# Moving half of a top-128 selection's rounds into the attention, and a gate computation behind the delta tiles

## The chip, the cores and the metric

The kernel runs on one core of a Trainium2 chip. The metric is the device time of one execution in microseconds. Engines are named as the profile names them: PE (TensorE, matrix products), DVE (VectorE), ACT (ScalarE), POOL (GpSimd), SP (SyncE, which issues the weight loads).

## The reference, cut to what matters

The whole model is two mixer-and-MLP layers, then two hybrid layers; only the hybrid layers are touched. 528 tokens (16 meta tokens and 512 real ones), width 1024. In each hybrid layer:

```
n = rms_norm(h)
proj = n @ w_in      # delta q, k, v, z; rates a, b; attention q (4 heads), k, v; index q (8 heads), k, w
g    = -exp(a_log) * softplus(a + dt_bias)        # the decay logarithms, softplus by log1p
score = einsum(relu(iq . ik), iw)                 # index scores, 512 x 512, causal in blocks of 64
sel   = top_k(score, 128)                         # 128 keys of each query
o_b   = softmax attention over the meta keys and the selected keys
o_a   = gated delta rule over chunks, with g and beta = sigmoid(b)
h = h + (sigmoid(n @ w_gate) * branches) @ w_out
h = h + conv_gated_mlp(rms_norm(h))
```

## The kernel before, in words

The residual stream lies transposed in SBUF, as 8 tiles of 128 channels by 528 tokens (`x`). A weight matrix is streamed in pieces of 1024 x 128. SP loads a piece, ACT rounds it to its high part (`w_hi`, L1317), POOL computes the low part (`w_lo`, L631, four instructions a piece), and PE multiplies: three products of high and low parts, 8 row blocks, two halves of the tokens, 48 matmuls a piece into one of two pairs of PSUM banks (`product`, L659). DVE then takes the result out of PSUM and scales it (`full()` and one `tensor_tensor`, semaphore `taken`). PE may start a piece only when the piece two before it has been taken. The order of each engine is written out by hand, and engines meet through semaphores alone, so an instruction that waits holds all that stands behind it on its engine.

In a hybrid layer (`layer`, twice) the pieces come in this order: the narrow ones (rates, index k), four of index q, twelve of the delta q, k, v (with convolution taps on DVE, `delta_taps`), attention k (`attn_k`), attention q (`attn_q`, 4), attention v, four gates (`gate_tile`), and then fillers that PE works on between the small products of the attention and of the delta units (`fill`, L1071).

Beside these takes DVE has:

- `decay_logs`: the decay logarithms, 18 small instructions of 20 values a partition, each waiting for the one before. It stands between the takes of the second and third index q tile. PE reads its result only at L1003, before the attention.
- `add_scores`: the index scores, of three query groups j = 1, 2, 3 with 256, 384 and 512 keys. (Group 0 has 128 keys and needs no selection.) They lie in `score[:, j-1, :]`.
- the top-128 selection: 16 rounds. A round takes each row's eight largest values (`dve.max`, `top_eight`) and overwrites them with a mark (`dve.match_replace`, `mark_eight`); the hardware shows the latter as a value load and a replacement. One `top_round` does this for the three groups, all maxima first. After 16 rounds `selection` turns marks into a bias for the attention's logits (`selb`): marked keys get 0, the others -1e30.
- rotations (`rope`), with products by a turning matrix on PE (`turn`, L944) that wait for `rope_done` of the tile before; and `inverse_root`, a reciprocal.

ACT squares `attn_k` behind its take, and PE sums the squares over rows (L887) before the second attention q piece is multiplied; the root of that sum scales `attn_k` at the end of its rotation (L2440).

In `attention(l, filler)` the four query groups follow each other: logits on PE, bias and maximum on DVE (`shift`), exponentials on ACT, `normalise` on DVE, turned probabilities and values on PE. Behind group j's last `normalise` DVE runs `prepare(u, l)`, the decay matrices and staged blocks of one unit of the delta rule: unit 0 ahead of the groups, units 1, 2, 4 behind groups 0, 1, 2, and unit 3 behind group 1 as well (`NEXT_UNIT`, `EARLY`). In it DVE writes differences, waits for ACT's exponential (`udt_exp`, L1809) and goes on. Then comes the take of a gate filler (`filler`, L2475). The bias of group 3 is first read in group 3's `shift`.

`x` is saved to memory ahead of the first gate tile (`x_saved`), and its eight tiles are then filled by the gates; tile 7 is written last, by the filler of group 3.

Of the kernel before, what the change touches and what calls it, by code (L numbers as in the profile page):

```python
# [22 lines left out]
P = 128  # L23
# [44 lines left out]
TURN_BANKS = (2, 0)  # L68
TAIL = 24 + TOP_GATES + len(FILLERS)
# [219 lines left out]
def build(nc, stream, xt, vec1, vec2, const1, const2, dist, lru_w, meta, saved_x, out):  # L289
# [93 lines left out]
    score = Area(nc, W + 2 * TILES4, end).take("index_score", [P, 3, SEQ])  # L383
    rest = Area(nc, W + 3 * TILES4, end)
# [1601 lines left out]
    def _(dve):  # L1986
# [3 lines left out]
        def step(i):  # L1990

            i.then_inc(dve_seq, c.made(dve_seq))
            return c.mine()
# [390 lines left out]
        def layer(l):  # L2384
# [127 lines left out]
            decay_logs()  # L2512
# [24 lines left out]
            delta_taps(11)  # L2537
            whole_tile(bk[:, :])
# [9 lines left out]
            top_round(latest)  # L2548
            whole_tile(bq[:, 3, :])
            rope(bq[:, 1, :], "a", False)  # L2550
            top_round(latest)
            top_round(latest)
            whole_tile(bv[:, :])
            rope(bq[:, 2, :], "a", False)
            top_round(latest)
            top_round(latest)
# [3 lines left out]
            top_round(latest)  # L2560
# [3 lines left out]
            top_round(latest)  # L2564
            top_round(latest)
# [3 lines left out]
            top_eight(latest)  # L2569
            gate_tile(3)  # L2570
            mark_eight(latest)
# [19 lines left out]
            attention(l, filler)  # L2591
# [97 lines left out]
        def top_round(latest):  # L2689

            top_eight(latest)
            mark_eight(latest)

        def top_eight(latest):

            for j in range(1, 4):
                s = score[:, j - 1, 0:P * (j + 1)]
                dve.wait_ge(*latest[j])
                latest[j] = step(dve.max(best[:, j - 1, :], s))

        def mark_eight(latest):

            for j in range(1, 4):
                s = score[:, j - 1, 0:P * (j + 1)]
                dve.wait_ge(*latest[j])
                latest[j] = step(dve.match_replace(s, best[:, j - 1, :], s, MARK))

# [4 lines left out]
        def selection(latest):  # L2712
            for j in range(1, 4):
                o = SEL_AT[j]
                step(dve.memset(selb[:, o:o + META], 0.0))
                dve.wait_ge(*latest[j])
                step(dve.tensor_scalar(selb[:, o + META:SEL_AT[j + 1]], score[:, j - 1, 0:P * (j + 1)], MARK, -BIG,
                                       ALU.not_equal, ALU.mult))
            dve.wait_ge(*c.mine())

# [11 lines left out]
        def prepare(u, l):  # L2732
# [4 lines left out]
            for h in range(A_HEADS):  # L2737

                i = dve.tensor_scalar(d[:, h, :], aux[:, 3, P * h:P * h + P], gt[:, 3, 4 * u + h:4 * u + h + 1], 0.0,
                                      ALU.subtract, ALU.min)  # L2740
                s = udt if h == A_HEADS - 1 else dve_seq
                i.then_inc(s, c.made(s))
            dve.wait_ge(udt_exp, c.next(udt_exp))
# [119 lines left out]
        def attention(l, filler):  # L2863
# [39 lines left out]
            for j in range(4):  # L2903
                if j:
                    dve.wait_ge(bt_full, c.next(bt_full, j + 1))
                for h in range(B_HEADS):
                    if h == TAKEN_BEFORE[j]:
                        filler(*ATTN_FILLERS[2 * j])
                    shift(j, h)
                    if h:  # L2910
                        normalise(j, h - 1)
                if TAKEN_BEFORE[j] == B_HEADS:
                    filler(*ATTN_FILLERS[2 * j])
                normalise(j, B_HEADS - 1)
                if j < 3:
                    prepare(NEXT_UNIT[j], l)
                    filler(*ATTN_FILLERS[2 * j + 1])
                if j + 1 in EARLY:
                    prepare(EARLY[j + 1], l)
# [129 lines left out]
```

## Time and profile before

| | |
|---|---|
| device time, median of 3 runs | 2867.77 us (2863.85 to 2867.82) |
| the profiled execution | 2867.53 us, span in the profile 2865.7 us |
| granted PE clock over the span | 0.996 of full |
| busy: PE, DVE, ACT, POOL | 2817.6, 1459.9, 1003.9, 1376.9 us |

The times in the profile run from the span's start. A matmul's end is modelled, and an engine's idle time is told beside the instruction that ends it, with what released it. The two hybrid layers begin at about 1105 and 1992 us.

### The profile page before, as it was taken

Reading aid. Unit: us, or ns where it says so; the run is one execution under the profiler, and the core shown is the slowest. Engines: PE = TensorE matmul, PEld = TensorE weight load, DVE = VectorE, ACT = ScalarE, POOL = GpSimd, SP = SyncE. Lnnn points to the kernel's source line nnn. Section 1 sums busy time; section 2 is a strip of 40 time slices with the busy share of each in tenths; the row PEclk is TensorE's granted clock in tenths of the full one; section 3 lists DMA queues with packets and bytes.
Section 4 is the critical chain, followed back from the end, with each engine's and each line's share of the span. In section 5 each row is a group of like instructions: output and inputs, shape, how many; then the busy total and the mean of one; then the engine's idle time right before and its main releaser. Section 6 shows DMA issues by size and latency. Waiting matters only on the chain.

```text
span 2865.7 us, 43924 instructions
## 1 busy us (share of the span) xinstructions
PE 2817.6 (98%) x17620; PEld 2478.3 (86%) x17620; DVE 1459.9 (51%) x2401; ACT 1003.9 (35%) x1497; POOL 1376.9 (48%) x1748
## 2 busy tenths in 40 slices
PE   9989999999999999999999999999999999999999
PEld 6768888877788888998899999999988899999887
DVE  8955322267532227896544544234788645444241
ACT  4453222255422224443343322223453335322221
POOL 6426554555654556442215555456543215555554
PEclk9999999999999999999999999999999999999999
DMA  5103332322332334323414223323322423332332
GB/s 188 59 25 103 101 96 89 100 97 76 96 96 92 95 101 125 98 74 93 109 57 142 88 89 92 94 86 93 112 81 67 106 82 116 97 103 89 100 92 74
DMA packets 122375, 270.05 MB, mean 94 GB/s; under 512 B 22608, under 2 KB 56784, under 8 KB 121936
## 3 DMA queue, kind: packets, MB, share of 16 engines
q1 hardware_dynamic: 73104, 246.05, 27.3%
q10 hardware_dynamic: 49088, 21.35, 2.8%
q8 instruction: 140, 2.29, 0.3%
q14 instruction: 43, 0.35, 0.0%
HBM read 249.30 MB, written 18.06 MB: 93 GB/s over the span
## 4 chain that ended last, share of the span: by engine, by line
issue 46%; POOL 37%; PE 16%; POOLq 1%; DVE 0%
POOL w_lo L631 37%; PE acc L659 15%; PE acc L1052 1%; PE aux L1052 1%; POOLq L628 0%; POOLq L625 0%; POOLq L631 0%; DVE x L2214 0%; PE aux L670 0%; PE aux L669 0%; POOLq L3041 0%
## 5 line engine op out<-in xcount | busy, mean ns | idle before, releaser
L631 POOL TENSOR_TENSOR w_lo<-w_raw,w_hi 128x256 fp32r<-128x256 f32 x1744 | 1376.7, 822 | 1472.5 <-ACT w_hi L1317 1471.9
L659 PE MATMUL acc<-n_hi,w_hi 128*128 128x264 f32 (+1 forms) x2824 | 756.8, 323 | 2.4 <-DVE index_k L2398 1.3
L659 PE MATMUL acc<-n_lo,w_hi 128*128 128x264 f32 (+1 forms) x2824 | 748.2, 320 | 0.0
L659 PE MATMUL acc<-n_hi,w_lo 128*128 128x264 f32 (+1 forms) x2824 | 746.1, 320 | 0.0
L1317 ACT ACTIVATE w_hi<-w_raw 128x1024 fp32r<-128x1024 f32 (+1 forms) x436 | 454.2, 1044 | 617.8 <-PE acc L659 561.8
L659 PEld LDWEIGHTS acc<-n_hi,w_hi 128*128 128x128 f32 x2824 | 470.5, 188 | 59.9 <-issue 15.0
L659 PEld LDWEIGHTS acc<-n_lo,w_hi 128*128 128x128 f32 x2824 | 467.3, 188 | 40.9 <-issue 2.6
L659 PEld LDWEIGHTS acc<-n_hi,w_lo 128*128 128x128 f32 x2824 | 467.3, 188 | 38.2
L2214 DVE TENSOR_TENSOR x<-x,acc 128x512 f32<-128x512 f32 (+1 forms) x144 | 99.7, 692 | 564.2 <-PE acc L659 519.3
L659 PE MATMUL acc<-hidden_lo,w_hi 128*128 128x512 f32 (+1 forms) x1040 | 343.3, 358 | 0.0
L659 PE MATMUL acc<-hidden_hi,w_lo 128*128 128x512 f32 (+1 forms) x1040 | 342.7, 357 | 0.0
L659 PE MATMUL acc<-hidden_hi,w_hi 128*128 128x512 f32 (+1 forms) x1040 | 342.7, 357 | 0.0
L659 PEld LDWEIGHTS acc<-hidden_lo,w_hi 128*128 128x128 f32 x1040 | 183.8, 188 | 31.0
L659 PEld LDWEIGHTS acc<-hidden_hi,w_hi 128*128 128x128 f32 x1040 | 183.5, 188 | 31.0
L659 PEld LDWEIGHTS acc<-hidden_hi,w_lo 128*128 128x128 f32 x1040 | 184.0, 188 | 30.0
L2375 DVE SCALAR_TENSOR_TENSOR unit_a<-acc,norm_scale 128x512 f32<-128x512 f32 x64 | 44.2, 691 | 196.8 <-PE acc L659 196.7
L1603 ACT ACTIVATE hidden_hi<-unit_b 128x512 fp32r<-128x512 f32 x64 | 40.5, 632 | 260.4 <-DVE unit_b L2380 260.4
L1071 PE MATMUL acc<-n_hi,w_hi 128*128 128x264 f32 x480 | 117.6, 326 | 4.7 <-DVE x L2475 2.7
L1774 ACT ACTIVATE squares<-unit_b 128x528 f32<-128x528 f32 x44 | 28.4, 646 | 261.8 <-DVE unit_b L2664 261.8
L2653 DVE TENSOR_TENSOR unit_a<-acc,norm_scale 128x528 f32<-128x528 f32 x44 | 31.1, 708 | 167.3 <-PE acc L659 167.2
L1071 PE MATMUL acc<-n_hi,w_lo 128*128 128x264 f32 x480 | 97.3, 284 | 0.0
L1071 PE MATMUL acc<-n_lo,w_hi 128*128 128x264 f32 x480 | 97.3, 284 | 0.0
(488 smaller groups left out, 3753.2 us busy)
## 6 DMA issues: line engine op xcount, KB each, us to landing
w_raw<-in_stream SPq DMA_DIRECT2D x420, 512.0 KB, 3.5
unit_blocks<-unit_scratch ACTq DMA_DIRECT2D x26, 256.0 KB, 3.9
w_raw<-in_stream SPq DMA_DIRECT2D x16, 384.0 KB, 3.0
unit_scratch<-unit_staged ACTq DMA_DIRECT2D x20, 256.0 KB, 2.8
saved_x<-x SPq DMA_DIRECT2D x2, 2112.0 KB, 10.0
x<-saved_x SPq DMA_DIRECT2D x16, 264.0 KB, 2.8
saved_gates<-root ACTq DMA_DIRECT2D x12, 264.0 KB, 2.1
unit_scratch<-unit_staged ACTq DMA_DIRECT2D x1, 2560.0 KB, 13.5
```

The source lines that it names most:

```text
L631: i = pool.tensor_tensor(wl[:, slot, s], raw[:, slot, s], wh[:, slot, s].bitcast(F32), ALU.subtract)
L659: last = pe.matmul(o, w[:, p % W_SLOTS, P * b:P * b + P], r, start=(b == 0 and i == 0), stop=(b == n - 1 and i == 2))
L1052: mm = pe.matmul(banks[:, 2 * g + s, 0:HALF], w[:, p % W_SLOTS, P * b:P * b + P], v[:, b, HALF * s:HALF * s + HALF], start=(b == 4 * g and ...
L1071: mm = pe.matmul(acc[:, s, 0:HALF], w[:, p % W_SLOTS, P * b:P * b + P], v[:, b, HALF * s:HALF * s + HALF], start=(b == 0 and i == 0), stop ...
L1317: act.activation(wh[:, q % W_SLOTS, 0:n], raw[:, q % RAW_SLOTS, 0:n], ACT.Copy)\
L1603: act.activation(hid_hi[:, q % 2, m, ROW], sb_[:, m % 2, 0:SEQ], ACT.Copy)\
L1774: act.activation(sqb[:, i % 2, :], sb_[:, i % 2, :], ACT.Silu).then_inc(csig, c.made(csig))
L2214: dve.tensor_tensor(xm, xm, a, ALU.add).then_inc(taken, c.made(taken))
L2375: dve.scalar_tensor_tensor(u, a, 0.0, scale[:, ROW], ALU.max, ALU.mult)\
L2653: dve.tensor_tensor(wide(ub[:, b, :]), a, wscale, ALU.mult).then_inc(taken, c.made(taken))
```

## The change

Three things move; nothing is added to or taken from what is computed.

1. `decay_logs()` goes from behind the second index q take to behind the taps of the last delta tile, ahead of the take of `attn_k`.
2. Group 3 takes only its first eight rounds before the attention (`top_round(latest, (1, 2))` leaves it out from then on). The eighth replacement writes the scores into tile 7 of `x` (`late_score`), since the old place is overwritten by the attention's output.
3. The other eight rounds of group 3 run in `attention`, from `LATE_ROUNDS`, (inside, behind) for groups 0, 1, 2: inside `prepare`, between the differences and the wait for ACT's exponential, 1, 2 and 0 rounds; behind `prepare`, ahead of the filler's take, 1, 2 and 2. `late_selection` follows the last.

```diff
--- before.py
+++ after.py
@@ -66,6 +66,7 @@
 EARLY, NEXT_UNIT = {2: 3}, (1, 2, 4)
 VALUE_FILL = [[3, 3, 2], [3, 2, 2, 1], [2, 2, 2, 1, 1], [2, 2, 1, 1, 2, 0]]
 TURN_BANKS = (2, 0)
+LATE_ROUNDS = [(1, 1), (2, 2), (0, 2)]
 TAIL = 24 + TOP_GATES + len(FILLERS)
 BRANCHES = TAIL + KEPT
 
@@ -381,6 +382,7 @@
     bq = Area(nc, W + TILES4, end).take("attn_q", [P, 4, T])
     ob = Area(nc, W + 2 * TILES4, end).take("attn_out", [P, 4, T])
     score = Area(nc, W + 2 * TILES4, end).take("index_score", [P, 3, SEQ])
+    late_score = x[:, KT - 1, 0:SEQ]
     rest = Area(nc, W + 3 * TILES4, end)
     ik = rest.take("index_k", [P, T])
     bk = rest.take("attn_k", [P, T])
@@ -2509,7 +2511,6 @@
             if l == 0:
                 x_normed(0)
                 x_normed(1)
-            decay_logs()
             whole_tile(iq[:, 2, :])
             inverse_root()
             whole_tile(iq[:, 3, :])
@@ -2535,6 +2536,7 @@
             delta_in(11)
             top_round(latest)
             delta_taps(11)
+            decay_logs()
             whole_tile(bk[:, :])
             for i in range(2):
                 top_round(latest)
@@ -2545,30 +2547,33 @@
             whole_tile(bq[:, 2, :])
             rope(bq[:, 0, :], "a", False)
             top_round(latest)
-            top_round(latest)
+            top_round(latest, (1, 2))
             whole_tile(bq[:, 3, :])
             rope(bq[:, 1, :], "a", False)
-            top_round(latest)
-            top_round(latest)
+            top_round(latest, (1, 2))
+            top_round(latest, (1, 2))
             whole_tile(bv[:, :])
             rope(bq[:, 2, :], "a", False)
-            top_round(latest)
-            top_round(latest)
+            top_round(latest, (1, 2))
+            top_round(latest, (1, 2))
             dve.wait_ge(x_saved, 16 * (l + 1))
             gate_tile(0)
             rope(bq[:, 3, :], "a", False)
-            top_round(latest)
+            top_eight(latest)
+            mark_eight(latest, (1, 2))
+            dve.wait_ge(*latest[3])
+            latest[3] = step(dve.match_replace(late_score, best[:, 2, :], score[:, 2, :], MARK))
             gate_tile(1)
             dve.wait_ge(droot_ready, c.next(droot_ready))
             scales_by_token()
-            top_round(latest)
-            top_round(latest)
+            top_round(latest, (1, 2))
+            top_round(latest, (1, 2))
             gate_tile(2)
             decay_sums()
             first_selection()
-            top_eight(latest)
+            top_eight(latest, (1, 2))
             gate_tile(3)
-            mark_eight(latest)
+            mark_eight(latest, (1, 2))
             selection(latest)
             dve.wait_ge(abe_out, c.next(abe_out))
             dve.wait_ge(*step(dve.tensor_tensor(gt[:, 7, :], gt[:, 0, :], gt[:, 6, :], ALU.mult)))
@@ -2588,7 +2593,7 @@
                 dve.tensor_tensor(wide(dz[:, m, :] if kind == "z" else rt[:, :]), a, wscale, ALU.mult)\
                     .then_inc(taken, c.made(taken))
 
-            attention(l, filler)
+            attention(l, filler, latest)
             step(dve.memset(decayed, 0.0))
             for s in range(UNITS + 1):
                 slot(s, filler)
@@ -2686,31 +2691,37 @@
             dve.wait_ge(iscore, c.at(iscore))
             return {j: step(dve.memset(score[0:64, j - 1, P * j + 64:P * j + P], -BIG)) for j in range(1, 4)}
 
-        def top_round(latest):
-
-            top_eight(latest)
-            mark_eight(latest)
-
-        def top_eight(latest):
-
-            for j in range(1, 4):
-                s = score[:, j - 1, 0:P * (j + 1)]
+        def top_round(latest, groups=(1, 2, 3)):
+
+            top_eight(latest, groups)
+            mark_eight(latest, groups)
+
+        def top_eight(latest, groups=(1, 2, 3)):
+
+            for j in groups:
                 dve.wait_ge(*latest[j])
-                latest[j] = step(dve.max(best[:, j - 1, :], s))
-
-        def mark_eight(latest):
-
-            for j in range(1, 4):
+                latest[j] = step(dve.max(best[:, j - 1, :], score[:, j - 1, 0:P * (j + 1)]))
+
+        def mark_eight(latest, groups):
+
+            for j in groups:
                 s = score[:, j - 1, 0:P * (j + 1)]
                 dve.wait_ge(*latest[j])
                 latest[j] = step(dve.match_replace(s, best[:, j - 1, :], s, MARK))
 
+        def late_rounds(latest, n):
+
+            for _ in range(n):
+                dve.wait_ge(*latest[3])
+                dve.wait_ge(*step(dve.max(best[:, 2, :], late_score)))
+                latest[3] = step(dve.match_replace(late_score, best[:, 2, :], late_score, MARK))
+
         def first_selection():
             step(dve.memset(selb[:, 0:META], 0.0))
             dve.wait_ge(*step(dve.tensor_copy(selb[:, META:SEL_AT[1]], const("ahead"))))
 
         def selection(latest):
-            for j in range(1, 4):
+            for j in range(1, 3):
                 o = SEL_AT[j]
                 step(dve.memset(selb[:, o:o + META], 0.0))
                 dve.wait_ge(*latest[j])
@@ -2718,6 +2729,13 @@
                                        ALU.not_equal, ALU.mult))
             dve.wait_ge(*c.mine())
 
+        def late_selection(latest):
+
+            o = SEL_AT[3]
+            step(dve.memset(selb[:, o:o + META], 0.0))
+            dve.wait_ge(*latest[3])
+            dve.wait_ge(*step(dve.tensor_scalar(selb[:, o + META:SEL_AT[4]], late_score, MARK, -BIG, ALU.not_equal, ALU.mult)))
+
         def per_head(a):
 
             return a.rearrange("p (o i) -> p o i", o=1).to_broadcast([P, A_HEADS, P])
@@ -2729,7 +2747,7 @@
         def by_head(bank):
             return bank.rearrange("p (h i) -> p h i", h=A_HEADS)
 
-        def prepare(u, l):
+        def prepare(u, l, latest=None, rounds=0):
 
             cs = slice(first(u), first(u) + (P if u else META))
             d, mt, qk = dt[u % 2], unit_out[:, u % 2, 0, :, :], unit_out[:, u % 2, 1, :, :]
@@ -2740,6 +2758,8 @@
                                       ALU.subtract, ALU.min)
                 s = udt if h == A_HEADS - 1 else dve_seq
                 i.then_inc(s, c.made(s))
+            if rounds:
+                late_rounds(latest, rounds)
             dve.wait_ge(udt_exp, c.next(udt_exp))
             dve.wait_ge(*step(dve.tensor_tensor(d, d, per_token(0, u), ALU.mult)))
             dve.wait_ge(ukq_full, c.next(ukq_full))
@@ -2860,7 +2880,7 @@
             if v >= 0:
                 scaled_out(v)
 
-        def attention(l, filler):
+        def attention(l, filler, latest):
             def shift(j, h):
                 w, o = META + P * (j + 1), SEL_AT[j]
                 dve.wait_ge(bs_full, c.next(bs_full))
@@ -2913,7 +2933,11 @@
                     filler(*ATTN_FILLERS[2 * j])
                 normalise(j, B_HEADS - 1)
                 if j < 3:
-                    prepare(NEXT_UNIT[j], l)
+                    inside, behind = LATE_ROUNDS[j]
+                    prepare(NEXT_UNIT[j], l, latest, inside)
+                    late_rounds(latest, behind)
+                    if j == 2:
+                        late_selection(latest)
                     filler(*ATTN_FILLERS[2 * j + 1])
                 if j + 1 in EARLY:
                     prepare(EARLY[j + 1], l)
```

## Rows read from the trace of the kernel before

**Rows 1.** The page's first part, PE's busy time and share.

```profile
PE 2817.6 (98%) x17620; PEld 2478.3 (86%) x17620; DVE 1459.9 (51%) x2401; ACT 1003.9 (35%) x1497; POOL 1376.9 (48%) x1748
```

**Rows 2.** The waits of PE: who for whom, us in total, times, longest.

```profile
PE aux L944 <- DVE attn_k L2440: 3.2, 2, 1.6
...
PE aux L1085 <- DVE unit_a L2739: 2.0, 2, 1.0
...
PE acc L1085 <- DVE x L2475: 0.8, 2, 0.5
...
PE aux L1257 <- DVE meta_probs L2901: 0.6, 2, 0.3
```

**Rows 3.** The timeline of DVE, layer 0: start, us, line, operation, [idle before].

```profile
1221.08 0.71 DVE L2445 TENSOR_TENSOR unit_a<-acc,norm_scale 128x528 f32<-128x528 f32 x1 [0.81 <-PE acc L659]
...
1235.76 0.69 DVE L2402 TENSOR_TENSOR attn_k<-acc,norm_scale 128x528 f32<-128x528 f32 x1
...
1254.28 0.71 DVE L2437 TENSOR_TENSOR attn_k<-attn_k,square_sum 128x528 f32<-128x528 f32 x1
...
1255.02 0.71 DVE L2440 TENSOR_TENSOR attn_k<-attn_k,root 128x528 f32<-128x528 f32 x1
...
1255.65 0.70 DVE L2402 TENSOR_TENSOR attn_q<-acc,norm_scale 128x528 f32<-128x528 f32 x1
```

**Rows 4.** The timeline of PE, layer 0, before the attention.

```profile
1239.72 1.05 PE L887 MATMUL aux<-unit_b,const 128*128 128x264 f32 x4
...
1255.78 1.16 PE L944 MATMUL aux<-attn_q,const 128*128 128x264 f32 x4 [1.60 <-DVE attn_k L2440]
```

**Rows 5.** The timeline of DVE, layer 1, around the decay logarithms.

```profile
2012.70 0.71 DVE L2402 TENSOR_TENSOR index_q<-acc,norm_scale 128x528 f32<-128x528 f32 x1 [4.78 <-PE acc L659]
...
2013.32 0.37 DVE L2229 TENSOR_SCALAR gates_by_token<-gates_by_token 128x20 f32<-128x20 f32 x1
...
2019.46 0.71 DVE L2402 TENSOR_TENSOR index_q<-acc,norm_scale 128x528 f32<-128x528 f32 x1
```

**Rows 6.** Line L2235: duration in ns, min/median/max.

```profile
L2235 DVE SCALAR_TENSOR_TENSOR gates_by_token<-gates_by_token x14: 178/179/686, 1133.5 to 2016.6; 128x20 f32<-128x20 f32 x14
```

**Rows 7.** The timeline of POOL, in both layers.

```profile
2015.83 2.83 POOL L631 TENSOR_TENSOR w_lo<-w_raw,w_hi 128x256 fp32r<-128x256 f32 x4 [1.47 <-ACT w_hi L1317]
...
1237.54 2.83 POOL L631 TENSOR_TENSOR w_lo<-w_raw,w_hi 128x256 fp32r<-128x256 f32 x4 [2.27 <-ACT w_hi L1317]
```

**Rows 8.** The timeline of ACT, layer 0.

```profile
1237.36 0.63 ACT L1625 ACTIVATE unit_b<-attn_k 128x528 f32<-128x528 f32 x1
```

**Rows 9.** The timeline of DVE, layer 1, the rotation of index_k.

```profile
2027.87 1.13 DVE L2437 TENSOR_TENSOR index_k<-index_k,unit_b 128x528 f32<-128x528 f32 x1
```

**Rows 10.** Line L2699, and the timeline of DVE in one top round.

```profile
L2699 DVE MAX8 best<-index_score x96: 386/540/679, 1226.1 to 2182.3; 128x8 f32<-128x256 f32 x32, 128x8 f32<-128x384 f32 x32, 128x8 f32<-128x512 f32 x32
...
1238.67 0.08 DVE L2706 MATCH_VALUE_LOAD index_score<-best,index_score 128x8 f32 x1
...
1239.33 1.47 DVE L2699 MAX8 best<-index_score 128x8 f32<-128x256 f32 x3
```

**Rows 11.** The timeline of DVE, layer 0, inside the attention.

```profile
1318.51 0.69 DVE L2744 TENSOR_TENSOR unit_a<-unit_a,gates_by_token 128x512 f32<-128x512 f32 x1 [2.82 <-ACT unit_a L1809]
...
1324.29 0.71 DVE L2475 TENSOR_TENSOR x<-acc,norm_scale 128x528 f32<-128x528 f32 x1 [1.74 <-PE acc L1071]
...
1338.66 0.69 DVE L2744 TENSOR_TENSOR unit_a<-unit_a,gates_by_token 128x512 f32<-128x512 f32 x1 [3.38 <-ACT unit_a L1809]
...
1345.72 0.71 DVE L2475 TENSOR_TENSOR x<-acc,norm_scale 128x528 f32<-128x528 f32 x1 [3.05 <-PE acc L1071]
...
1371.97 0.71 DVE L2475 TENSOR_TENSOR x<-acc,norm_scale 128x528 f32<-128x528 f32 x1 [5.10 <-PE acc L1071]
```

**Rows 12.** PE in mixer 0: its timeline, then a window (busy times, PEclk, DMA).

```profile
189.22 1.07 PE L769 MATMUL aux<-const,softmax 128*128 128x128 f32 x8 [2.79 <-ACT probs_t L1451]
...
190.00:194.00 4.00, 4.00 (x43) 3.83 (x43) 0.00 (x0) 2.77 (x3) 0.00 (x0) 0.57 0.00 0
```

## The prediction

> **What bounds the kernel now.** I read the page first, then the waits of PE, then the timelines of PE and DVE around the changed code in both layers. The page has PE busy for 98% of the span [rows 1]. PE's product of one weight piece sets the pace, and a change to DVE's order can move the time only where PE waits for DVE, now or afterwards. The waits of PE name few such places inside the two layers [rows 2]: 1.6 us before the rotation of the first attention query (L944, it waits for attn_k, L2440), 1.0 us before the queries of unit 0 (L1085, it waits for unit_a, L2739), 0.5 and 0.3 us where the first keys wait for the last gate tile (L2475), 0.3 us for the meta probabilities (L1257). All happen once a layer.
>
> The DVE timeline says which of them hang together. The last time before the attention that DVE sits idle for PE's product is at 1221.08 (0.81 us) [rows 3]. From there to the end of attn_k's rotation, 1255.02 + 0.71 = 1255.73, it runs without a gap: taps, memsets, six top rounds, the takes, a reciprocal, the rotation. PE starts the next rotation at 1255.78, after a wait of 1.60 us [rows 4]. So in this stretch DVE is the path, with no slack. From 1255.78 to about 1300 PE has no listed wait, although DVE is almost as full; the waits of 0.5 and 1.0 us are the end of that lag. Layer 1 repeats this 883 us later.
>
> **The change, part by part.** The sum is made against the profiled execution's own 2867.5 us (span 2865.7 and 1.8 around it); the median of the runs is 0.3 higher, so the sum stands for both.
>
> *Decay logarithms, old place.* They leave the spot between the second and third index_q tile. There, in layer 1, DVE had just waited 4.78 us for PE [rows 5], so nothing on the path goes away. In layer 0 DVE is full there, but no wait of PE is named between the logarithms and the end of the index scores, and DVE again idles for PE before 1221.08: lateness saved earlier is not carried past that idle. I count 0; the bounds are 0 and 0.2 us.
>
> *Decay logarithms, new place.* They stand behind the taps of delta tile 11, ahead of the take of attn_k at 1235.76 [rows 3], inside the gapless stretch. Everything queued behind them on DVE goes later: the take of attn_k, four rounds, two takes, the reciprocal, the rotation PE waits for. The six rounds before that rotation are still complete. So their full duration D lands on PE. There are 18 small dependent instructions. In layer 1 they took 2019.46 - 2013.32 = 6.14 us [rows 5]. The same form takes 0.18 us or up to 0.69 us [rows 6], long ones falling where POOL is busy. In layer 1, a POOL batch of four (2015.83, 2.83 us) [rows 7] covers five of them in 2.9 us where five free ones would take 5 x 0.21 = 1.05: a batch costs 1.85. Beyond it the first and the third were 0.2 long each. Free: 6.14 - 1.85 - 0.4 = 3.9 us. At the new place one batch falls in, at 1237.54 [rows 7], since its w_hi stands ahead of ACT's wait for attn_k; the next w_hi stands behind that wait. D = 3.9 + 1.85 = 5.8 us a layer, bounds 3.9 (no batch) and 7.6 (two).
>
> What waits there: ACT squares attn_k at 1237.36 [rows 8] and would now do so at about 1242.3, so the sum over rows (L887), which PE started at 1239.72 without a wait [rows 4], waits some 3.3 us. The rest appears at the attn_q rotation. Both are parts of one sum, not two costs.
>
> *Contention of the moved rotation.* PE's product of the second attention query now ends late too, so the next POOL batch meets attn_k's rotation, whose steps take 0.71 us now [rows 3]; the same form took 1.13 us in layer 1 beside POOL [rows 9]. Two steps at 0.42 make C = 0.8 us, bounds 0 and 1.2 (three steps).
> The Trainium skill (SBUF — State Buffer, "Who interferes with whom") says that a DVE instruction with two SBUF inputs and a GpSimd instruction that reads SBUF exclude each other for a whole instruction. If it did not hold here and the long rows were chance, D would be 3.9 and C nothing, and the sum 2875.3; the rows of either form [rows 3, 6, 9] have both lengths, as the rule wants it.
>
> *Rounds of group 3.* Eight maxima and eight replacements of 512 elements leave the stretch before the attention. A replacement starts at 1238.67 with its value load and its successor at 1239.33: 0.66; a maximum of 0.68 us, whose successor starts 0.08 before its end as the replacement's does, makes 0.60. So 1.26 us a round [rows 10], 10 us a layer, with the selection 0.4 more. All of it stands behind attn_k's rotation, where PE does not wait. What it can buy is the end of the lag: 0.8 + 2.0 + 0.6 = 3.4 us for both layers [rows 2]. Below that nothing is left, since PE's products fill the rest; the lower bound is 2.0, if the last gate and the meta wait stay.
>
> *The late rounds.* One group alone is a chain. In [rows 3] a dependent step starts 0.74 us after its predecessor, an independent one 0.63 after. A maximum of 0.68 + 0.03, a load of 0.07 and a replacement of 0.67 + 0.03 [rows 3, 10] give 1.48 us a round. The places for them are idle now [rows 11]: inside unit 1's preparation 2.82 us for one round, behind it 1.74 for one; inside unit 2's 3.38 for two (2.96), behind it 3.05 for two; behind unit 4's 5.10 for two and the selection (0.7 at most). All fit, by 0.1 to 1.4 us, and the longest of 96 maxima is 0.68 us [rows 10], though POOL was busy beside many. I count 0; without cover a round costs 1.48.
> The Trainium skill (VectorE: DVE Perf Modes, "The DRAIN you can't avoid") holds that a semaphore after each instruction costs nothing over one after the last. By it a late round would be 1.26 us; the row here gives 0.11 more for a dependent step, and the measurement decides. The sum is the same by either.
>
> *The clock.* PE's new idle before the attn_q rotation is 1.6 + 5.8 + 0.8 - 3.3 = 4.9 us. After an idle of 2.79 us the granted clock of the next 4 us was 0.57 [rows 12], mostly the lower level, 1.2 of 2.4 GHz: 4 x 0.43 = 1.7 us lost. Behind the rotation PE is the path again, so I add 1.7 us a layer; behind the 3.3 us idle the same loss is covered by the wait that follows. Bounds: 0 and 3.4 us a layer (the same loss twice).
>
> Sum: 2867.5 + 2 x (5.8 + 0.8) + 2 x 1.7 - 3.4 = 2880.7 us.
>
> **Rivals.**
> A. The clock holds through the idle: 2867.5 + 13.2 - 3.4 = 2877.3. For it: the idle falls into two parts, and the clock may fall inside it and be back. Against: 2.79 us was enough.
> B. The logarithms are short and hide partly: D 3.9, C 0, clock kept: 2867.5 + 7.8 - 3.4 = 2871.9. For it: DVE is free of POOL for 1.8 us at that point. Against: the batch at 1237.54 does not depend on anything moved.
> C. Faster. DVE's lateness at attn_k's rotation is not paid, and only the relief stays: 2867.5 - 3.4 = 2864.1. Place: L944. It decides as soon as D + C + clock stays under 1.7 us a layer, the relief. It needs at least 4 us of DVE slack between 1221 and 1255.7, or an early gain in layer 0 that PE's list of waits doesn't show. The wait of 1.60 us speaks against both.
> D. The late rounds spill. If each takes 0.5 us more than its gap, 8 a layer make 2 x 4 = 8 us more: 2888.7. Two gaps leave only 0.1 to 0.4 us, but the others are wide.
>
> **Chances.** My forecast 0.46, A 0.22, B 0.13, C 0.10, D 0.05, in between 0.04. A measurement here tells a change from none at about 0.2%, 5.7 us. Above 2873.5 lie the forecast, A, D and some of the rest: 0.75. B lies within: 0.15 with its neighbours. C is faster: 0.10. The range from 2871 to 2884 leaves out C, D and the far end of the clock's bound. The forecast's own range is 2877 to 2884.
>
> **What would show it.** In the changed profile: PE waits for attn_k (L2440's successor) some 5 us a layer instead of 1.6, and a new wait of about 3 us before the sum over rows of unit_b; the logarithms take 5 to 6 us a layer; a window with a granted clock near 0.6 behind the rotation; no wait of PE for unit_a at L2739's successor; DVE busy inside the preparations with no longer waits of PE in the attention. The prediction is wrong if the wait for attn_k stays below 2 us, or if PE waits more in the attention than now.

## The result and the profile after

| | before | after |
|---|---|---|
| device time, median of 7 runs each | 2865.07 us (2863.68 to 2867.82) | 2876.25 us (2873.58 to 2878.53) |
| the profiled execution | 2867.53 us, span 2865.7 us | 2876.15 us, span 2874.1 us |

The ratio is 1.0039, with a 95% interval from 1.0029 to 1.0048: the change costs 11.2 us (8.3 to 13.8). The forecast was 2880.7 us, or 13.2 us more than before. The measured time is slower, as forecast, and lies in the stated range from 2871 to 2884, but 0.8 us below the forecast's own range (2877 to 2884) and nearest to rival A's 2877.3.

The profiled execution of the kernel before lies near the upper end of that kernel's range, so the two profiled executions differ by 8.6 us only. Times are compared below by their medians, and stretches by one profiled execution of each kernel.

Busy times hardly differ from [rows 1], and PE was again busy for 98% of the span:

```profile
PE 2817.7 (98%) x17620; PEld 2479.2 (86%) x17620; DVE 1464.8 (51%) x2401; ACT 1004.1 (35%) x1497; POOL 1380.7 (48%) x1748
```

The waits of PE are where the loss shows. (The changed file has its lines some two later: L944 is now L946, L887 is L889, L1071 is L1073, L1085 is L1087, L2440 is L2442.)

```profile
PE aux L946 <- DVE attn_k L2442: 7.7, 2, 4.9
...
PE aux L889 <- ACT unit_b L1627: 6.2, 2, 3.1
...
PE acc L1073 <- DVE x L2477: 2.7, 4, 0.9
PE acc L1054 <- issue: 2.5, 2, 1.3
PE acc L1143 <- issue: 2.5, 2, 1.3
...
PE aux L1259 <- DVE meta_probs L2921: 0.5, 2, 0.3
```

Against [rows 2], the wait for attn_k has grown from 3.2 to 7.7 us in all, the sum over rows waits 6.2 us where it waited nothing, and the waits of 2.0 and 0.8 us for unit 0's queries are gone. The new total is 13.9 us, 10.7 more than 3.2.

The timeline of DVE in layer 0 answers to [rows 3]. The eighteen small instructions begin at 1233.87, and the take of attn_k starts at 1239.64:

```profile
1233.87 0.16 DVE L2231 TENSOR_SCALAR gates_by_token<-gates_by_token 128x20 f32<-128x20 f32 x1
...
1235.02 3.47 DVE L2237 SCALAR_TENSOR_TENSOR gates_by_token<-gates_by_token 128x20 f32<-128x20 f32 x7
...
1239.64 0.70 DVE L2404 TENSOR_TENSOR attn_k<-acc,norm_scale 128x528 f32<-128x528 f32 x1
...
1258.19 1.11 DVE L2439 TENSOR_TENSOR attn_k<-attn_k,square_sum 128x528 f32<-128x528 f32 x1
1259.33 1.11 DVE L2442 TENSOR_TENSOR attn_k<-attn_k,root 128x528 f32<-128x528 f32 x1
```

That is D = 5.77 us (5.78 in layer 1). Seven of the L2237 form take 3.47 us; without a POOL batch beside them the same seven take 1.46 us (experiment 7 below). Here the batch stands over them:

```profile
1235.65 2.81 POOL L633 TENSOR_TENSOR w_lo<-w_raw,w_hi 128x256 fp32r<-128x256 f32 x4 [2.27 <-ACT w_hi L1319]
```

The last two steps of the rotation took 1.11 us each instead of 0.71 [rows 3], so C = 0.8 in layer 0. In layer 1 only one of them did, C = 0.4.

PE's timeline, against [rows 4], and the windows around the second wait:

```profile
1241.08 0.71 PE L889 MATMUL aux<-unit_b,const 128*128 128x264 f32 x2 [3.08 <-ACT unit_b L1627]
```

```profile
1260.50 2.13 PE L946 MATMUL aux<-attn_q,const 128*128 128x264 f32 x4 [4.87 <-DVE attn_k L2442]
...
1263.62 0.51 PE L661 MATMUL acc<-n_hi,w_hi 128*128 128x264 f32 x2
```

```profile
1256.00:1260.00 4.00, 0.00 (x0) 0.00 (x0) 3.90 (x5) 1.94 (x3) 3.14 (x4) 1.00 0.00 0
1260.00:1264.00 4.00, 3.50 (x15) 1.76 (x16) 2.39 (x4) 0.00 (x0) 1.03 (x1) 0.57 0.36 131
...
2128.00:2132.00 4.00, 1.65 (x5) 1.34 (x5) 3.88 (x15) 2.35 (x4) 0.00 (x0) 0.82 0.46 133
2132.00:2136.00 4.00, 4.00 (x26) 3.89 (x26) 4.00 (x11) 3.97 (x6) 2.81 (x4) 0.75 0.00 0
```

The rotation is attn_q's, and the product behind it starts 3.12 us after it, where before it started 1.69 us after (1255.78 to 1257.47): the granted clock was 0.57 of full behind 4.87 us of idle, mostly the lower level of 1.2 GHz, and that took 3.12 - 1.69 = 1.4 us. In layer 1 it fell already behind the first wait, to 0.82 and 0.75 of full in two windows. The product that ran slowly there stands ahead of the second wait, which was shorter for it (2.84 us), so it cost nothing.

Last, the attention. The late rounds of layer 0, against [rows 11]:

```profile
1338.95 0.68 DVE L2716 MAX8 best<-x 128x8 f32<-128x512 f32 x1
1339.67 0.09 DVE L2717 MATCH_VALUE_LOAD x<-best,x 128x8 f32 x1
1339.75 0.68 DVE L2717 MATCH_REPLACE8 x<-best,x 128x512 f32<-128x512 f32 x1
1340.46 0.69 DVE L2716 MAX8 best<-x 128x8 f32<-128x512 f32 x1
...
1342.41 0.69 DVE L2764 TENSOR_TENSOR unit_a<-unit_a,gates_by_token 128x512 f32<-128x512 f32 x1 [0.47 <-ACT unit_a L1811]
...
1349.48 0.71 DVE L2477 TENSOR_TENSOR x<-acc,norm_scale 128x528 f32<-128x528 f32 x1
```

A round takes 1.51 us (1338.95 to 1340.46). Inside unit 2's preparation 0.47 us of its 3.38 us of idle is left, behind it nothing: the take at 1349.48 follows the last replacement without an idle. No wait of PE in the attention has grown by more than 0.2 us in all.

To compare kernels by layer, I also read how long PE takes from one product to another, from their starts in the timeline. "Head" is from the transposes of the rates, where the layer starts, to the first rotation of an attention query. "Middle" is from there to the first product of delta_q and delta_k. "Tail" is from there to the first product of v_tok and unit_blocks. Layer 0 / layer 1, us:

| kernel | head | middle | tail |
|---|---|---|---|
| before | 134.13 / 133.24 | 49.97 / 49.74 | 98.19 / 98.00 |
| after | 140.51 / 139.50 | 49.15 / 47.72 | 98.38 / 98.05 |
| 1 rounds only | 135.40 / 133.21 | 47.79 / 47.78 | 98.36 / 98.13 |
| 2 logarithms only | 140.53 / 139.40 | 51.82 / 51.35 | 98.30 / 98.05 |
| 5 balanced | 132.36 / 131.45 | 47.67 / 47.67 | 98.20 / 98.14 |
| 8 PE kept busy | 140.53 / 139.84 | 47.73 / 47.72 | 96.33 / 96.35 |
| 10 changed, narrow products | 140.52 / 139.83 | 49.17 / 49.30 | 96.33 / 96.30 |

(In layer 0 of run 1 the clock also dipped near the layer's start, to 0.70 of full over 1122 to 1126, and the head is 1.3 us longer for it.)

### The profile page after: what moved, and what is told of

Same layout as the page of the kernel before. It is cut to its first block, busy times and chain, and to the rows that moved or that the text cites. A ratio compares the mean times of both kernels' runs of the same rounds, so it can differ in the third digit from the quotient of the medians.

```text
span 2874.1 us, 43926 instructions
## 1 busy us (share of the span) xinstructions
PE 2817.7 (98%) x17620; PEld 2479.2 (86%) x17620; DVE 1464.8 (51%) x2401; ACT 1004.1 (35%) x1497; POOL 1380.7 (48%) x1748
## 4 chain that ended last, share of the span: by engine, by line
PE 90%; DVE 7%; issue 2%; ACT 1%; POOL 0%; ACTq 0%; DVEq 0%; POOLq 0%
PE acc L661 68%; PE acc L1073 5%; PE aux L1087 3%; PE acc L710 3%; PE acc L1054 2%; PE aux L1054 2%; PE acc L694 1%; PE acc L1285 1%; DVE conv_out L2109 1%; DVE index_score L2710 1%; PE aux L964 1%; PE aux L946 1%; DVE best L2703 1%; PE aux L851 0%; PE acc L1087 0%
## 5 line engine op out<-in xcount | busy, mean ns | idle before, releaser
L1073 PE MATMUL acc<-n_hi,w_hi 128*128 128x264 f32 x480 | 117.6, 326 | 4.8 <-DVE x L2477 2.7
L1073 PE MATMUL acc<-n_hi,w_lo 128*128 128x264 f32 x480 | 97.4, 284 | 0.0
L1073 PE MATMUL acc<-n_lo,w_hi 128*128 128x264 f32 x480 | 97.3, 284 | 0.0
```

The costliest lines, as they stand in the source:

```text
L1073: mm = pe.matmul(acc[:, s, 0:HALF], w[:, p % W_SLOTS, P * b:P * b + P], v[:, b, HALF * s:HALF * s + HALF], start=(b == 0 and i == 0), stop ...
```

## The experiments

Each ratio is to the kernel before, run on the same chip.

**1. The moved rounds alone.** `decay_logs()` is back at its old place.

```diff
+            decay_logs()
             whole_tile(iq[:, 2, :])
...
             delta_taps(11)
-            decay_logs()
             whole_tile(bk[:, :])
```

> The changed kernel with the decay logarithms back at their old place: only the rounds of group 3 move. Place theory: the whole loss belongs to the logarithms' place, and the late rounds cost nothing, so this is faster than before by the relief alone, 3.4 to 4.3 us (the waits for the last gate tile, unit_a and the meta probabilities gone): ratio 0.9985 to 0.9988. PE's wait for attn_k is again 1.6 us a layer. Rival, the late rounds cost PE time in the attention: ratio 1.000 or above, with longer waits of PE for DVE there.

Measured: 2861.94 us, ratio 0.9987 (0.9978 to 0.9996). PE waits for attn_k as before:

```profile
PE aux L946 <- DVE attn_k L2442: 3.2, 2, 1.6
```

The middle is 2.18 and 1.96 us shorter than before, the tail hardly changed. So the relief is 4.1 us by the profile, and the late rounds show no cost.

**2. The logarithms alone.** The kernel before, with `decay_logs()` moved as in the change and all rounds where they were.

```diff
-            decay_logs()
             whole_tile(iq[:, 2, :])
...
             delta_taps(11)
+            decay_logs()
             whole_tile(bk[:, :])
```

> The kernel before with the decay logarithms alone moved behind the last delta tile's taps, all rounds where they were. Place theory: 5.8 us of logarithms and 0.8 us of contention a layer, 1.4 us of clock in one or both layers, and no relief: 13 to 16 us slower, ratio 1.0046 to 1.0056, with PE waiting 3.1 us for the sum over rows and 3 to 5 us for attn_k. Rival, moved rounds carry part of the loss: 8 us or less, ratio below 1.003.

Measured: 2879.94 us, ratio 1.0048 (1.0034 to 1.0061). The loss belongs to the logarithms alone, 13.8 us; less run 1's gain of 3.7 us that makes some 10 us, where the whole change measured 11.2:

```profile
PE aux L944 <- DVE attn_k L2440: 7.8, 2, 4.9
...
PE aux L887 <- ACT unit_b L1625: 6.2, 2, 3.1
```

Its head is the changed kernel's, and its middle is 1.85 and 1.61 us longer than before's, since the clock fell behind the second wait in both layers (4.87 and 2.91 us). In layer 1 it had fallen behind the first wait too. So what the forecast assumed for both layers did happen in layer 1 of this run.

**3. The logarithms later.** Both parts of the change, but `decay_logs()` stands behind the rotation of the second attention query and the two rounds after it, where DVE's lateness does not reach PE.

```diff
             delta_taps(11)
-            decay_logs()
             whole_tile(bk[:, :])
...
             rope(bq[:, 1, :], "a", False)
             top_round(latest, (1, 2))
             top_round(latest, (1, 2))
+            decay_logs()
             whole_tile(bv[:, :])
```

> The changed kernel with the decay logarithms still late, but behind the rounds that follow the rotation of the second attention query, where DVE now has idle time. Place theory: the same instructions cost little there, since PE starts a piece when the piece two before it is taken: ratio as of the kernel with only the rounds moved, 0.9985 to 0.9995. Rival, the logarithms cost their length wherever they stand late (DVE is the bound of the whole stretch up to the attention): ratio 1.002 or more.

Measured: 2862.95 us, ratio 0.9988 (0.9979 to 0.9997), not told apart from run 1. The same 18 instructions cost little there: by the profile the middle is 48.43 and 48.44 us, 0.65 us a layer longer than run 1's, with a new wait of PE for the rotation of the second attention query:

```profile
PE aux L946 <- DVE attn_q L2439: 0.8, 2, 0.4
```

So it was the place that cost, not their number.

**4. The logarithms paid for by rounds.** As changed, but four group-3 maxima and replacements a layer go from ahead of attn_k's rotation to behind it.

```diff
             for i in range(2):
-                top_round(latest)
-                top_round(latest)
+                top_round(latest, (1, 2))
+                top_round(latest, (1, 2))
...
             rope(bq[:, 0, :], "a", False)
             top_round(latest)
-            top_round(latest, (1, 2))
+            top_round(latest)
```

(and likewise three of the four short rounds behind the next two rotations)

> The changed kernel, logarithms at the new place, but four rounds of group 3 that stood between the take of attn_k and its rotation are done behind the rotation instead: DVE's chain up to the rotation loses 4 x 1.25 = 5.0 us. Place theory: the wait of PE for attn_k falls by as much, the 3.1 us wait for the sum over rows stays but is one part of the same sum, so the time falls by 10 us and the clock's 1.4 against the changed kernel, to 2865 us, ratio 0.9995 to 1.0005. Rival, the stall in front of the sum over rows is a cost of its own, added to the other: only 2 x 1.7 us come back, ratio 1.002 to 1.003.

Measured: 2865.98 us, ratio 0.9998 (0.9989 to 1.0007). The wait for attn_k is gone from PE's list, while the first wait stays as it was, and now is what is paid. The middles are 47.66 and 47.67 us:

```profile
PE aux L889 <- ACT unit_b L1627: 6.2, 2, 3.1
```

The heads are 135.51 and 136.43 us, 1.4 and 3.2 us longer than before's. The wait of 3.1 us is the same in both layers; in layer 1 the clock fell behind it, and no second wait covered that:

```profile
2124.00:2126.00 2.00, 2.00 (x5) 1.59 (x6) 2.00 (x9) 2.00 (x4) 0.00 (x0) 0.50 0.16 59
```

So the same fall as in layer 1 of the changed kernel costs 1.8 us once it is not covered.

**5. Balanced.** The logarithms at the old place (run 1), and two group-3 rounds a layer go from ahead of attn_k's rotation to behind it.

```diff
             for i in range(2):
-                top_round(latest)
-                top_round(latest)
+                top_round(latest, (1, 2, 3)[:3 - i])
+                top_round(latest, (1, 2, 3)[:3 - i])
...
             rope(bq[:, 0, :], "a", False)
             top_round(latest)
-            top_round(latest, (1, 2))
+            top_round(latest)
             whole_tile(bq[:, 3, :])
             rope(bq[:, 1, :], "a", False)
-            top_round(latest, (1, 2))
+            top_round(latest)
```

> The kernel with only the rounds moved (logarithms at the old place), and two more rounds of group 3 taken from ahead of attn_k's rotation and done behind it, where DVE has idle time: 2 x 1.25 = 2.5 us less in DVE's chain against a wait of PE of 1.6 us. Place theory: that wait goes, 2 x 1.6 = 3.2 us faster than with the rounds alone: 2865.9 - 4.0 - 3.2 = 2858.7 us, ratio 0.997 to 0.998, faster than both kernels. Rival, the two rounds are paid behind the rotation: ratio 0.9985 to 0.999 as before.

Measured: 2857.82 us, ratio 0.9975 (0.9965 to 0.9985), the best of all, 7 us under the kernel before. The top of PE's list has no wait for attn_k:

```profile
PE aux L760 <- DVE row_values L2149: 7.0, 3, 3.9
PE aux L771 <- ACT probs_t L1453: 5.3, 3, 2.8
PE acc L710 <- DVE lru_lo L2301: 3.0, 3, 1.4
PE acc L1073 <- DVE x L2477: 2.7, 4, 0.9
```

The head is 1.8 us a layer shorter than before's, the wait of 1.60 us [rows 4] and a little more, and the middle 2.2 us.

**6. All late rounds in one gap.** On run 1:

```diff
-LATE_ROUNDS = [(1, 1), (2, 2), (0, 2)]
+LATE_ROUNDS = [(0, 0), (0, 0), (0, 8)]
```

> Only the rounds moved, but all eight late ones stand in one gap, behind unit 4's preparation, where the changed kernel's DVE has 1.8 us left after two. Cover theory: a round is free only in idle time, so 6 x 1.5 - 1.8 = 7.2 us a layer come back as a wait of PE for the gate's take, 14 us or more with the clock: ratio 1.003 to 1.006. Rival, PE has work of its own to run ahead with in the attention, and a late round costs nothing wherever it stands: ratio 0.9985 to 0.999.

Measured: 2879.34 us, ratio 1.0055 (1.0041 to 1.0069).

```profile
PE acc L1073 <- DVE x L2477: 17.5, 6, 7.4
```

So rounds in the attention are free only up to the idle that they are put into. Eight rounds of 1.5 us and the selection in 5.10 us of idle [rows 11] make PE wait 7.4 us for the gate tile's take behind them, in each layer. The tails are 8.7 and 9.5 us longer than run 1's, since the clock fell as well, to 0.56 and 0.50 of full in the 4 us around the end of the wait.

**7. POOL's batch apart.** As changed, but ACT rounds the next weight piece behind its square of attn_k, so POOL's batch comes after the logarithms.

```diff
                 silu_of(11)
-                job()
...
                 square_of(bk)
                 gain(bk)
+                job()
```

> The changed kernel, with ACT's rounding of one weight piece put behind its squares of attn_k instead of ahead, so that no POOL batch runs beside the logarithms. Contention theory: they fall from 5.8 to 3.9 us a layer, 3.7 us in all against the changed kernel, ratio 1.0025 to 1.0035 against before. Rival, the long instructions are a matter of the chain and not of POOL: the logarithms stay at 5.8 us and the ratio at 1.0039.

Measured: 2874.46 us, ratio 1.0034 (1.0021 to 1.0046).

```profile
1232.93 0.17 DVE L2231 TENSOR_SCALAR gates_by_token<-gates_by_token 128x20 f32<-128x20 f32 x1
...
1234.08 1.46 DVE L2237 SCALAR_TENSOR_TENSOR gates_by_token<-gates_by_token 128x20 f32<-128x20 f32 x7
...
1236.70 0.70 DVE L2404 TENSOR_TENSOR attn_k<-acc,norm_scale 128x528 f32<-128x528 f32 x1
```

```profile
1239.73 5.65 POOL L633 TENSOR_TENSOR w_lo<-w_raw,w_hi 128x256 fp32r<-128x256 f32 x8 [7.29 <-ACT w_hi L1319]
```

D falls to 3.77 us, so the batch's share of it is 2.0 us. That is the prediction's split (3.9 and 1.85). The run agrees with the rule of the Trainium skill weighed there (SBUF — State Buffer, "Who interferes with whom"), that the two engines shut each other out: the seven instructions take 3.47 us under the batch and 1.46 us without it. The time fell by 1.4 us only, where 3.7 were expected. The heads, 138.50 and 137.89 us, are 2.0 and 1.6 us shorter than the changed kernel's, since the first wait is 1.1 us a layer instead of 3.1; but the second is 4.9 us in both layers, the clock fell to 0.50 behind it in both, and the middles are 0.8 and 2.0 us longer:

```profile
1256.00:1260.00 4.00, 2.45 (x8) 1.37 (x12) 2.37 (x4) 0.00 (x0) 2.08 (x2) 0.50 0.19 32
...
2144.00:2148.00 4.00, 2.43 (x8) 1.38 (x12) 2.36 (x4) 0.00 (x0) 2.11 (x2) 0.50 0.21 46
```

**8. PE kept busy.** As changed, with eight products a layer whose result nobody reads, put where PE would wait: three ahead of the sum over rows, five ahead of the rotation.

```diff
             jobs(1, T)
+            for _ in range(3):
+                pe.matmul(aux[:, 3, :], scale[:, 0:P], scale[:, 0:SEQ], start=True, stop=True)
             all_rows_sum(square_tiles[0])
...
             jobs(1, T)
+            for _ in range(5):
+                pe.matmul(aux[:, 3, :], scale[:, 0:P], scale[:, 0:SEQ], start=True, stop=True)
             pe.wait_ge(rope_done, c.next(rope_done))
             turn(bq[:, 0, :], "a")
```

> The changed kernel, with three and five extra products on PE, into an unused bank that nobody reads, ahead of the two waits of 3.1 and 4.9 us a layer. Clock theory: PE's granted clock stays at its upper level behind the waits, the rotation and its sums take 1.7 us instead of 3.1 in the first hybrid layer, and the time falls by about 1.4 us, ratio near 1.0034; the time can't be told from the changed kernel's, the profile can. Rival, the slow stretch behind the wait is not of idle time: a window behind the rotation again shows about 0.57.

Measured: 2870.56 us, ratio 1.0019 (1.001 to 1.0028). The direction was expected, the size not: 5.7 us less than the changed kernel instead of 1.4.

```profile
1258.29 1.16 PE L946 MATMUL aux<-attn_q,const 128*128 128x264 f32 x4 [0.59 <-DVE attn_k L2446]
```

```profile
1256.00:1260.00 4.00, 3.41 (x17) 1.26 (x16) 3.33 (x4) 0.00 (x0) 2.83 (x3) 1.00 0.02 3
```

The head is the changed kernel's to 0.3 us, and the middle is 47.73 / 47.72 at full clock. That is the 1.4 us of layer 0. The rest stands in the tail, 2.05 and 1.70 us shorter, far behind the edit. There the changed kernel and the kernel before have an idle of PE that the profile puts down to "issue", naming no engine; here it is missing.

**9 and 10. Narrow products.** The same eight products, 16 columns wide, at the same places, in the balanced kernel (9) and in the changed one (10).

```diff
+                pe.matmul(aux[:, 3, 0:16], scale[:, 0:P], scale[:, 0:16], start=True, stop=True)
```

> The run with PE kept busy came out 5.7 us under the changed kernel where the clock alone was to give 1.4. In its profile an idle of PE put down to issue, 1.2 to 1.3 us ahead of the value product (acc from v_tok and unit_blocks) in each layer, was gone. Open: does that idle hang on how many products stand ahead of it in PE's stream, or on the clock and the timing. This kernel is the balanced one (no waits for attn_k, clock kept) with the same eight extra products a layer at the same two places, but 16 columns wide, so that they take little time (eight at 0.1 us or less). Theory stream position: the issue idle is gone as with the wide ones, 2 x 1.3 = 2.6 us less, some 0.8 us a layer of cost: 1 us under the balanced kernel, ratio to the kernel before about 0.9971 where the balanced one had 0.9975; the rows tell better than the time: no PE wait named issue at the value product. Theory timing: the issue idle stays at 2.4 us in all, and the kernel is 0 to 1.6 us slower than the balanced one, 0.9975 to 0.9981.

> The changed kernel with the same eight narrow products a layer: they are too short to fill PE's waits, which should stay near 7.7 us for attn_k and 6.2 us for the sum over rows, with the granted clock near 0.57 behind the wait in layer 0. Theory stream position: the issue idle at the value product is gone, and the kernel is about 2.6 us under the changed kernel, ratio about 1.0030. Theory timing: the idle stays, and the ratio is that of the changed kernel, 1.0039, or 0.0003 more. If the clock falls here and the issue idle is gone all the same, the surplus of the run with PE kept busy is two things, clock and stream.

Measured: (9) 2858.3 us, ratio 0.9972 (0.996 to 0.9983); (10) 2873.26 us, ratio 1.0025 (1.0015 to 1.0036). The same place in PE's timeline, first in the changed kernel, then in run 10:

```profile
1408.03 1.13 PE L1143 MATMUL acc<-v_tok,unit_blocks 128*128 128x128 f32 x8 [1.24 <-issue]
```

```profile
1406.01 1.16 PE L1147 MATMUL acc<-v_tok,unit_blocks 128*128 128x128 f32 x8
```

The window behind run 10's second wait in layer 0 has the same clock as the changed kernel's:

```profile
1260.00:1264.00 4.00, 3.49 (x15) 1.75 (x16) 2.40 (x4) 0.00 (x0) 1.04 (x1) 0.57 0.47 126
```

The idle is gone in both. In run 10 PE's waits (5.0 and 7.7 us in all) are nearly those of the changed kernel, and the clock fell behind the second wait, of 3.85 us, in both layers: the middles are 49.17 and 49.30 us. So the surplus of run 8 does not come from the clock; it comes with eight more products in PE's stream. The tail is 1.8 to 2.1 us a layer shorter in both runs. Run 9 gives it back at once. There the narrow products stand on PE's path, and three of them took 0.74 us where 0.1 us each was expected; the head of layer 1 is 1.7 us longer than run 5's, that of layer 0 3.0 us, with the clock at 0.62 near its start. It is no faster than run 5.

**What PE waits for there.** The value product reads `v_tok`, which ACT writes, and ACT is late. First the changed kernel, then run 10; lines with ACTq are the issues of transfers by ACT:

```profile
1400.07 2.81 ACTq L1833 DMA_DIRECT2D unit_blocks<-unit_scratch  x1
...
1406.22 0.53 ACTq L1836 DMA_DIRECT2D qk_t<-unit_scratch  x1
1406.79 1.14 ACT L1863 ACTIVATE v_tok<-aux,norms_by_token 128x128 f32<-128x128 f32 x4 [6.16 <-issue]
```

```profile
1399.37 1.87 ACTq L1837 DMA_DIRECT2D unit_blocks<-unit_scratch  x1
...
1404.67 1.15 ACT L1867 ACTIVATE v_tok<-aux,norms_by_token 128x128 f32<-128x128 f32 x4 [4.72 <-PE aux L1114]
```

In run 10 ACT starts `v_tok` as soon as PE's product for it is done. In the changed kernel that product is done at 1405.32, and ACT starts 1.47 us later, when its issues of the unit's transfers are through: one of them took 2.81 us instead of 1.87, and the whole batch 1.4 us longer than in run 10. It is so in both layers of all twelve kernels: without the extra products one issue of this batch takes 0.7 to 0.9 us longer, and `v_tok` starts 1.4 to 1.5 us behind its product; with them it starts at once. The DMA view shows what else differs. In each of the eighteen stretches without extra products (nine kernels, two layers) a load of instructions, one packet of 0.02 MB on the queue named instruction, falls among these issues, some 6.5 to 7 us ahead of the value product:

```profile
q8 instruction: 1, 0.02, 3.0%
```

(The changed kernel, from 1400 to 1402 us.) In the six stretches with extra products it falls 12.5 to 14 us ahead, before the batch begins. Only PE's stream differs between runs 5 and 9, so it is PE's stream that moves the load. Why a load there would hold up ACT's issues is not shown.

## Why the prediction was right, and where its sizes were off

**What bounds, and D.** Right. DVE has no slack between 1221 and the end of attn_k's rotation; the logarithms measured 5.77 us against 5.8, made of 3.77 free and 2.0 for one POOL batch (run 7). Runs 1 and 2 put the loss on this one line of the change, run 3 shows it to be the place. Rival C (slack at L944) is out. Rival B, too: its short logarithms came only when the batch was moved.

**C.** 0.8 us was right for layer 0, and twice too much for layer 1 (0.4). D + C was 13.2 us for both layers in the sum, and the head measured 6.38 and 6.26, 12.6 us.

**The clock.** This term was mis-sized: 3.4 us in the sum, 1.4 us in the profile. The step that failed is "behind the 3.3 us idle the same loss is covered", which I took to leave a second, unchanged fall for the second wait. In layer 1 the clock fell behind the first wait and not behind the second, which the slow product had shortened to 2.84 us. One of four waits was paid for in time. The forecast and rival A (the clock holds) each describe one layer, and the measured 2876.25 us is nearer to A's 2877.3. Nothing in the prediction could tell which layer pays; in run 2 and in run 10 both did.

**The relief.** Also mis-sized, the other way: 3.4 us in the sum, 4.1 by run 1's profile and 3.7 by its ratio. In the changed kernel the middles are 0.82 and 2.02 us shorter than before's; with 1.4 us for the clock in layer 0 the relief is 2.2 and 2.0 us. The step that failed is "Below that nothing is left": of the 2.18 us that run 1 gains in the middle of layer 0 the listed waits of 0.5 and 1.0 us are 1.5, and the rest sits in gaps too short for the list. The wait for the meta probabilities, which the sum counted as gone, stayed (0.5 us for 0.6).

**The late rounds.** Counted at 0, and so it was, with 1.51 us a round for the 1.48 worked out. (The Trainium skill, VectorE: DVE Perf Modes, "The DRAIN you can't avoid", has a semaphore after each instruction cost nothing, and the prediction took 1.26 us from it. Rounds of either kind carry a semaphore on each instruction here. What differs is that a late one waits for the instruction just ahead of it, so the 0.25 us more do not test what the page says.) The gap behind unit 2's preparation is used up. Run 6 shows rival D's mechanism, with 7.4 us of wait a layer, under another distribution than the change's.

**The balance.** The profiled execution took 2876.15 us, 4.55 under the sum. The clock is 2.0 of it, D + C 0.6, the relief 0.8; 1.65 us lie ahead of the first head, where nothing was changed and the two executions differ; the tails take 0.2 of it back. That makes 4.85; the 0.3 us over are not traced. Taken as a difference between medians, 13.2 us were forecast and 11.2 measured: the sum was built on one execution of the kernel before, which was 2.5 us longer than the median.

**Not settled.** Why a load of instructions among ACT's issues goes with a longer issue, how many extra products are enough, and what makes the 0.4 to 0.8 us a layer by which the tail shrinks beyond the idle at the value product. In layer 0 that comes behind another batch of ACT's issues, which took 6.33 us in the changed kernel and 5.44 us in run 10; a load of instructions fell among them in both. Nor do the runs say why the clock falls behind one wait of some 3 us and not behind the other.

## What to carry to other kernels

Before small dependent work is moved, look in the timeline for the last time that its engine sat idle for the bottleneck: everything put between there and the next wait of the bottleneck is paid in full (5.8 us a layer here), and the same work a few instructions past that wait cost 0.65 us (run 3). A cut and an addition in one change are to be tried apart: here one was worth 4 us and the other cost 14, and with the cut alone, and two more rounds a layer moved behind the wait, the kernel is 7 us faster than before (run 5). When idle places are to be filled, each round has its own: eight rounds in five gaps cost nothing that shows, eight in one cost 9 us a layer (run 6). When an idle is put down to "issue", look at what the engine that writes the operand was doing: here it was issuing transfers.

## What the runs showed of the hardware

The clock granted to PE fell behind idles of 4.87 us (layer 0 of the changed kernel and of run 2, both layers of run 7), 3.85 us (both layers of run 10) and 2.91 us (layer 1 of run 2), and not behind one of 2.84 us (layer 1 of the changed kernel). Behind the first wait, of 3.1 us, it fell in layer 1 and not in layer 0, in the changed kernel and in runs 2 and 4 alike. Each fall cost 1.4 to 2.1 us where PE was the path (1.4 in layer 0 of the changed kernel, 1.8 in layer 1 of run 4, 2.1 and 1.9 in run 7, by the middles of 49.92 and 49.67 us). Products that nobody reads, put into the waits, kept it at 1.00 (run 8).

The granted clock also differs between executions of one kernel. Of 27 of the kernel before, on one chip, the 17 with 0.998 over the span took 2865.4 us in the mean and the 7 with 0.996 took 2868.0 us.

Eight more products a layer in PE's stream, 512 or 16 columns wide, removed an idle of 1.2 to 1.3 us some 150 us later, and shortened the stretch around it by 1.7 to 2.1 us a layer. With them a load of instructions no longer fell among ACT's issues of transfers, and `v_tok`, which PE waits for, was on time. A program's time can so change by 0.1% through an edit that does nothing else; an experiment that adds instructions has to be read by stretches, not by its total.

A small DVE instruction of 20 values took 0.18 us free and 0.65 us in the median of the 14 at L2237 when POOL's batch of four stood over most of them.
